# A layernorm's centring and squares placed later among the products of a decoder layer

## What was changed

The centring of a tile, its square and the addition of the square get new places in the list of products. Before, two tiles are centred ahead at (STATS, P2), and each following place adds a square and centres the tile two further on; after, each place centres one tile and adds the square of the tile before it. The places of the two mean broadcasts and the two variance broadcasts on TensorE, of the splits ahead of them and of the roots behind them move too. `SQUARED` is read by ScalarE as well, `WIDE` by TensorE.

```diff
-WIDE = {(STATS, P6): (1, 0), (STATS, P7): (2, 1), (STATS + 2, Q5): (3, 0), (STATS + 2, P2): (4, 1)}
-SQUARED = {(STATS, P7): 0, (STATS, Q3): 1, (STATS, P4): 2, (STATS + 1, P1): 3, (STATS + 1, Q5): 4, (STATS + 1, P6): 5,
-           (STATS + 1, P2): 6, (STATS + 1, P7): 7}
+WIDE = {(STATS, P2): (1, 0), (STATS, Q3): (2, 1), (STATS + 2, P6): (3, 0), (STATS + 2, P7): (4, 1)}
+SQUARED = {(STATS, P4): 0, (STATS + 1, P1): 1, (STATS + 1, Q5): 2, (STATS + 1, P6): 3, (STATS + 1, P2): 4,
+           (STATS + 1, P7): 5, (STATS + 1, Q3): 6, (STATS + 1, P4): 7}
...
                 if (s, n) == (STATS, P1):
                     mean_half(0)
-                if (s, n) == (STATS, P6):
+                if (s, n) == (STATS, P2):
                     mean_half(1)
-                if (s, n) == (STATS, P2):
-                    centre(0)
-                    centre(1)
                 if (s, n) in SQUARED:
                     c = SQUARED[s, n]
-                    add_to_variance(c)
-                    if c + 2 < KT:
-                        centre(c + 2)
-                if (s, n) == (STATS + 1, Q3):
+                    centre(c)
+                    if c:
+                        add_to_variance(c - 1)
+                if (s, n) == (STATS + 2, P1):
+                    add_to_variance(KT - 1)
                     variance_half(0)
-                if (s, n) == (STATS + 2, Q5):
+                if (s, n) == (STATS + 2, P6):
                     variance_half(1)
-                if (s, n) == (STATS + 2, P2):
+                if (s, n) == (STATS + 2, P7):
                     first_root(upper, 2)
-                if (s, n) == (STATS + 2, P7):
+                if (s, n) == (STATS + 2, Q3):
                     last_root(upper, 2)
-                if (s, n) == (STATS + 2, Q3):
+                if (s, n) == (STATS + 2, P4):
                     first_root(lower, 3)
                 if (s, n) == (STATS + 3, P1):
                     last_root(lower, 3)
```

## What the kernel has to compute

```python
def layernorm(x, g, b):
    xf = x.astype(jnp.float32)
    mu = jnp.mean(xf, axis=-1, keepdims=True)
    var = jnp.mean(jnp.square(xf - mu), axis=-1, keepdims=True)
    y = (xf - mu) * lax.rsqrt(var + EPS)
    return (y * g.astype(jnp.float32) + b.astype(jnp.float32)).astype(x.dtype)

def conformer_conv(val, glu_gate, w_dw, b_dw, ln_g, ln_b, w_pw):
    u = val * jax.nn.sigmoid(glu_gate)
    c = lax.conv_general_dilated(u, w_dw[:, None, :], ...) + b_dw   # 31 causal taps for each channel
    c = jax.nn.silu(layernorm(c, ln_g, ln_b))
    return c @ w_pw
```

## Where the time went without the edit

| | before |
|---|---|
| time, median of 3 (lowest to highest) | 1086.62 us (1086.45 to 1086.69) |
| the profiled execution: time, span | 1086.62 us, 1084.8 us |
| TensorE busy | 1078.7 us (99%) |
| VectorE busy | 858.3 us (79%) |
| ScalarE busy | 493.7 us (46%) |
| GpSimd busy | 377.7 us (35%) |

### Profiler output for the unedited kernel

How to read it: one execution, slowest core, us unless ns; L and a number is a source line. 1 busy time by engine, 2 the same in 40 slices (tenths; PEclk the granted TensorE clock), 3 DMA queues, 4 the chain that set the end, 5 groups by cost and what they waited for, 6 DMA issues and landing times.

```text
span 1084.8 us, 16293 instructions
## 1 busy us (share of the span) xinstructions
PE 1078.7 (99%) x5944; PEld 877.0 (81%) x5944; DVE 858.3 (79%) x1233; ACT 493.7 (46%) x961; POOL 377.7 (35%) x303
## 2 busy tenths in 40 slices
PE   9999999999999999999999999999999999999998
PEld 7888888888888888888777777888888888888887
DVE  5998998989999895775899987567669777376775
ACT  6543353443334444632666665424437335344332
POOL 1059888887778879753001001000000000000000
PEclk9999999999999999999999999999999999999999
DMA  9902231421334233658778676655545743334655
GB/s 347 361 1 79 78 118 43 155 78 41 125 111 142 78 134 100 245 155 248 210 222 200 211 197 218 205 167 171 186 129 191 263 155 117 97 117 138 208 178 194
DMA packets 65594, 173.83 MB, mean 160 GB/s; under 512 B 6776, under 2 KB 15736, under 8 KB 63192
## 3 DMA queue, kind: packets, MB, share of 16 engines
q1 hardware_dynamic: 39376, 100.64, 27.7%
q10 hardware_dynamic: 22688, 51.26, 14.5%
q0 software_dynamic: 3456, 20.97, 7.3%
HBM read 133.29 MB, written 55.41 MB: 174 GB/s over the span
## 4 chain that ended last, share of the span: by engine, by line
PE 92%; DVE 3%; DMA 2%; ACT 1%; SPq 1%; issue 1%; POOL 0%; ACTq 0%; DVEq 0%
PE psg L981 38%; PE psg L787 24%; PE psb L1222 11%; PE psg L1132 7%; PE psg L818 2%; PE psb L1046 1%; PE psg L1103 1%; PE psg L1222 1%; DMA x_rows<-x_rows 1%; PE psg L1163 1%; PE psb L1163 1%; PE psg L847 1%; PE psg L1175 1%; PE psg L1064 1%; PE psg L1098 1%; ACT probs L1632 1%
## 5 line engine op out<-in xcount | busy, mean ns | idle before, releaser
L1280 POOL TENSOR_TENSOR pair_w<-early_raw,pair_w 128x512 fp32r<-128x512 f32 x143 | 192.5, 1356 | 88.3 <-ACT pair_w L1488 88.1
L981 PE MATMUL psg<-early_hi,pair_w 128*128 128x512 f32 x704 | 217.0, 390 | 0.3
L981 PE MATMUL psg<-h_hi,pair_w 128*128 128x512 f32 x528 | 162.4, 389 | 0.0
L981 PEld LDWEIGHTS psg<-early_hi,pair_w 128*128 128x128 f32 x704 | 131.8, 188 | 29.0 <-issue 1.4
L1488 ACT ACTIVATE pair_w<-early_raw 128x512 fp32r<-128x512 f32 x143 | 87.1, 626 | 135.9 <-POOL early_raw L1296 96.2
L2165 DVE SCALAR_TENSOR_TENSOR psb<-conv,cols,psb 128x510 f32<-128x510 f32 (+6 forms) x196 | 137.3, 741 | 0.0
L981 PE MATMUL psg<-early_lo,pair_w 128*128 128x512 f32 x352 | 137.0, 389 | 0.0
L981 PEld LDWEIGHTS psg<-h_hi,pair_w 128*128 128x128 f32 x528 | 99.1, 188 | 20.5
L1263 POOL TENSOR_TENSOR rstd<-mean_sq,expo 128x4 f32<-128x4 f32 x3 | 3.1, 1020 | 298.9 <-DVE mean_sq L1968 279.6
L981 PE MATMUL psg<-h_lo,pair_w 128*128 128x512 f32 x264 | 102.7, 389 | 0.0
L1954 DVE TENSOR_TENSOR w_lo<-w_raw,w_hi 128x1024 fp32r<-128x1024 f32 x49 | 60.0, 1225 | 40.6 <-ACT w_hi L1401 36.9
(11 more groups left out here) (352 smaller groups left out, 2372.4 us busy)
## 6 DMA issues: line engine op xcount, KB each, us to landing
w_raw<-weights SPq DMA_DIRECT2D x52, 512.0 KB, 3.6
gates<-ring ACTq DMA_DIRECT2D x30, 512.0 KB, 3.3
w_sums<-w_pairs POOLq DMA_DIRECT2D x12, 1024.0 KB, 8.7
ring<-gates ACTq DMA_DIRECT2D x24, 512.0 KB, 4.4
early_raw<-w_pairs SPq DMA_DIRECT2D x11, 1024.0 KB, 5.5
early_raw<-w_pairs SPq DMA_DIRECT2D x11, 768.0 KB, 4.5
block_raw<-w_sums SPq DMA_DIRECT2D x32, 256.0 KB, 3.2
block_raw<-w_pairs SPq DMA_DIRECT2D x24, 256.0 KB, 3.9
```

The source lines that it names most:

```text
L981: mm = nc.tensor.matmul(bank, pair_w[:, at_w, w, k * P:(k + 1) * P], r[:, k, :], start=(not onto and k == 0 and m == 0), stop=(k == KP - 1 ...
L1280: nc.gpsimd.tensor_tensor(pair_w[:, at_w, 1, :], early_source(s, n), pair_w[:, at_w, 0, :].bitcast(F32), ALU.subtract).then_inc(early_spli ...
```

## Measured

Run time went up by 0.67%.

| | before | after |
|---|---|---|
| time, median (lowest to highest), 6 runs each | 1086.65 us (1086.32 to 1088.59) | 1094.76 us (1093.08 to 1096.32) |
| ratio to before, 95% interval | | 1.0067 (1.0057 to 1.0079) |
| span of the profiled execution | 1084.8 us | 1092.9 us |

The changed kernel is slower by 7.3 us by the ratio (6.2 to 8.6), and by 8.1 us in the two profiled spans. The prediction was 1091.1 us, and its range ended at 1092.6 us.

The account below looks back on a forecast made before the run. TensorE, busy for 99% of the span, was taken to bound the kernel. From 1086.8 us for no change, one wait of 4.7 us, less perhaps 0.2 us, led to 1091.1 us, between 1088.4 and 1092.6.

Parts of the forecast that it names:

- the broadcast start: First variance broadcast on TensorE: could start at about 466.6 us, where its place is 461.9.
- the seventh square: On ScalarE: needs the addition before it, as both use one PSUM buffer, so it starts only at 457.3 us.
- the last square: On ScalarE: stands behind the reads and DMA issues of P4, which queue behind the seventh square to 461.9 us.
- the work from it to the end of the split: Ahead of the first variance broadcast: square 1.0, addition 1.2, cast about 0.8, low part 1.67 us.
- the price of the wait: TensorE at the first variance broadcast: one wait of 4.7 us, of which perhaps 0.2 us returns.
- all that lies behind the wait: After the broadcast: the root's slack absorbs its shift, and nothing later is idle enough to give the wait back.
- 0.2 us come back: VectorE's third take: perhaps 0.2 us returns because a shorter piece of the root stands ahead of it.

## Afterwards

### Why the prediction was wrong

**The main cause.** The change is slower because the last of the eight squares comes 8.4 us later (461.74 us instead of 453.33), so that the first variance broadcast, which stands in TensorE's queue, waits 4.5 us for its operands, and TensorE comes out of that wait at half its clock. With the squares and the mean broadcasts put back alone, and the variance broadcasts and roots left at the later places, the kernel took 1087.83 us, 0.9997 of before (0.9978 to 1.0016): nothing of the loss is left within that interval.

**What was right.** The prediction had the broadcast start at about 466.6 us instead of 461.9; it started at 466.70 instead of 462.03. The steps to it held too: the seventh square waits for the addition ahead of it (457.25; 457.3 was forecast), ScalarE's reads and DMA issues of product P4 follow, and the last square stands behind them (461.74; 461.9 was forecast). That the end was met to 0.1 us is in part luck: the square came 0.16 us early, and the work from it to the end of the split took 4.91 us instead of 4.67. With the last square moved ahead of the reads and issues, the time fell to 1090.68 us (1.0027 of before). In the profiled execution of that kernel, an untypical one of 1099.48 us, the broadcast's wait fell to 1.0 us, 2.1 us of the drop by ScalarE's order and the rest by a split that ran faster (0.43 and 0.69 us instead of 0.90 and 1.66). The Trainium skill says in "TensorE: Matmul & The Clock Gate", section "Architectural detail: the array is 16× 32×32, not 1× 128×128", that ScalarE's queue is strictly first in, first out; the trace agrees: the last square started at 461.74, right behind the two issues (460.39 to 461.64), though VectorE had finished the addition that it needed at 459.53.

**The step that failed: the price of the wait.** The prediction put the loss at 4.7 us for the wait, less 0.2, and took all that lies behind the wait to move along without a cost. The measured loss is 7.3 us by the ratio. In the profiled execution it is 8.07 us at the first attention scores: the wait is 4.67 of it, as forecast, and the term that was put at nothing is the clock, 2.83 us more. A second term stands behind that one: a path of DMA and rotations that does not move along with TensorE.

- *The clock.* TensorE came out of the wait at half the granted clock, the 1.2 GHz level; 14 matmuls took 6.01 us instead of 3.18, 2.83 us more. The windows show a granted clock of 0.57 and 0.74 in the two stretches of 5 us behind the wait, where the kernel before has 1.00. The Trainium skill, in "TensorE: Matmul & The Clock Gate", section "HAM oscillation — how this bites in real kernels", describes matmuls that resume at the reduced rate behind a wait for data; the trace agrees. With the wait filled by 20 matmuls whose result is not used, the clock stayed at 1.00 there, so the fall belongs to the wait. A shorter wait of 1.75 us, in the profile of the kernel with the variance broadcasts two places later, left the clock at 1.00; two waits of 1.0 us with two matmuls between them, in the profile of the kernel with the last square ahead of the reads, did not.
- *The path of the keys and queries.* Filling the wait kept the clock up at that place and brought no time: 1.0077 of before (1.0057 to 1.0097), against 1.0067 unfilled. In the profiled execution a wait of 1.7 us for the store of the ring, the buffer from which the results of a pair are stored, came in its place. With the results of the last pair (K and V) kept apart from the ring as well, it was a wait of 2.7 us at the first attention scores. What lies there is seen when the kernel before is delayed by the same 20 matmuls alone. That costs 6.8 us for 4.5 us of work (1093.87 us, 1.0063, 1.0046 to 1.0080), though no clock falls where the delay is. The second eight of the first scores need rotated queries. The path to them has the key rows come by DMA, VectorE rotate them, ScalarE issue the rotated keys and then read the queries, and VectorE rotate those. In the kernel before this path ends 0.2 us ahead of TensorE. When TensorE comes 4.3 us later, the key rows land 6.15 us later; TensorE waits 1.66 us at the scores, and in that execution its clock falls behind the wait, 1.7 us more.

So a delay of 4.5 us at this place costs about 7 us whether TensorE idles or works through it. In the profile of the changed kernel the clock's 2.83 us make TensorE late enough that the path of the keys does not show; it ends 0.6 us ahead of the scores that need it.

**Smaller terms.** The prediction had 0.2 us come back, since less of the root stands ahead of one of VectorE's takes. Some 0.4 us did: in the kernel before TensorE stood near 482 us for a weight tile, behind a chain that ran over the root and a take, and in the changed kernel it does not. Against it stand 0.8 us that the prediction did not have, at a wait of 0.5 us for the store of the ring. With K and V apart from the ring this wait is gone, and the changed kernel still took 1.0076 of before, so it is no part of the loss that can be measured.

**What stays open.** Why the key rows land 6.15 us later when TensorE is 4.3 us late: their two transfers of 64 KB were issued 4.27 us later (500.92 against 496.65) and took some 2 us longer, in a stretch in which the DMA engines are busy without a gap (a share of 0.99 to 1.03 from 495 to 510 us). Which other transfer holds them was not tried. How much of the 7.3 us the clock makes in the median execution is not shown either: with the same wait of 4.5 us and K and V apart from the ring it cost 1.6 us in the profile instead of 2.83, and a wait of 0.4 us at the scores stood behind it. And 5 of 21 executions of the unchanged kernel, run beside four of the altered kernels, took 1092.27 to 1094.99 us at a mean clock of 0.997 to 0.998; none of them was profiled.

### What to carry to other kernels

Where one engine is busy for 99% of the time, find for each piece of work moved elsewhere the instruction of that engine which consumes it, and recompute the arrival through the single buffers and the in-order queues on the way; that part of the forecast was good to 0.2 us. Then price the delay: add what the engine loses when its clock falls behind the wait, and look for the next place where it meets a second path, here one with 0.2 us of slack 57 us later. A bare delay, put into the unchanged kernel as work whose result is not used, shows in one run whether a delay costs more than itself, here 6.8 us for 4.5.

### What the runs showed of the hardware

Behind a wait of 4.5 us twelve matmuls of 128 x 512 in a row started 0.427 us apart instead of 0.227. Behind a wait of 1.75 us they kept their pace in one profile, while behind one of 1.66 us, and behind two of 1.0 us, they did not in others. It differs between executions of one program: with the kernel before delayed, two executions of four had a mean granted clock of 1.000 and two of 0.998.

The second half of the ring's store, 512 KB issued while weights and tables were loading, landed after 10.9 to 20.3 us in the profiles; in the execution with 20.3 us TensorE stood 6.1 us for it.
